# The first norm with tokens on partitions, and the first weight chunk in front of the index products

**Trace summary.** How to read it: one execution, slowest core, us unless ns; L and a number is a source line. 1 busy time by engine, 2 the same in 40 slices (tenths; PEclk the granted TensorE clock), 3 DMA queues, 4 the chain that set the end, 5 groups by cost and what they waited for, 6 DMA issues and landing times. The chain is left out here.

```text
span 1642.8 us, 37246 instructions
## 1 busy us (share of the span) xinstructions
PE 1530.5 (93%) x15430; PEld 1237.9 (75%) x15430; DVE 938.3 (57%) x1110; ACT 765.1 (47%) x957; POOL 117.5 (7%) x66
## 2 busy tenths in 40 slices
PE   5999899999999989999999999889999898999996
PEld 4998777899999989999887878865555555555553
DVE  3487524166665468755200524566877677777774
ACT  2346315334433468532113225234667566667673
POOL 0311400001342000001200000000000000000000
PEclk8999989999999999999999999999999999999998
DMA  7555465745555535542122223348999999999992
GB/s 236 170 167 180 127 198 162 249 145 164 180 183 187 188 110 165 169 155 78 54 78 77 77 84 131 101 181 320 407 408 390 349 373 409 408 408 386 408 393 113
DMA packets 197323, 360.10 MB, mean 219 GB/s; under 512 B 12221, under 2 KB 140586, under 8 KB 197034
## 3 DMA queue, kind: packets, MB, share of 16 engines
q1 hardware_dynamic: 197162, 357.82, 60.8%
HBM read 355.03 MB, written 1.05 MB: 217 GB/s over the span
## 5 line engine op out<-in xcount | busy, mean ns | idle before, releaser
L350 PE MATMUL psum<-proj_r 128*128 128x256 f32 x1472 | 367.6, 289 | 14.6 <-DVE proj_r L335 7.8
L351 PE MATMUL psum<-proj_r 128*128 128x256 f32 x1472 | 364.5, 287 | 0.0
L319 DVE TENSOR_TENSOR ring_r<-ring,proj_r 128x2048 fp32r<-128x2048 f32 x94 | 226.4, 2409 | 164.3 <-ACT proj_r L314 163.5
L350 PEld LDWEIGHTS psum<-proj_r 128*128 128x128 f32 x1472 | 288.5, 196 | 18.2 <-issue 9.0
L2272 DVE COPY ring<-proj 128x2048 f32 x189 | 226.6, 1222 | 117.0 <-POOLq L1330 66.1
L351 PEld LDWEIGHTS psum<-proj_r 128*128 128x128 f32 x1472 | 288.6, 196 | 0.1
L314 ACT ACTIVATE proj_r<-ring 128x2048 fp32r<-128x2048 f32 x93 | 177.4, 1908 | 108.8 <-PE psum L354 108.6
L1708 ACT ACTIVATE ring<-proj 128x1024 f32 x188 | 191.4, 1051 | 14.7 <-issue 11.1
L354 PE MATMUL psum<-proj_r,ring_r 128*128 128x256 f32 x1472 | 193.1, 284 | 2.7 <-DVE ring_r L319 2.6
L354 PEld LDWEIGHTS psum<-proj_r,ring_r 128*128 128x128 f32 x1472 | 184.6, 193 | 3.1 <-DVE ring_r L319 3.1
L440 PE MATMUL psum<-u,ring 128*128 128x256 f32 x512 | 125.3, 391 | 6.1 <-ACT proj L1541 6.1
(11 more groups left out here) (514 smaller groups left out, 2300.5 us busy)
## 6 DMA issues: line engine op xcount, KB each, us to landing
ring<-in_w_in SPq DMA_DIRECT2D x65, 1024.0 KB, 5.1
proj<-in_w_exp_gate SPq DMA_DIRECT2D x128, 512.0 KB, 8.1
proj<-in_w_exp_up SPq DMA_DIRECT2D x128, 512.0 KB, 10.3
proj<-in_w_exp_down SPq DMA_DIRECT2D x128, 512.0 KB, 8.7
ring<-in_w_ada SPq DMA_DIRECT2D x24, 1024.0 KB, 7.8
ring<-in_w_ffn_in SPq DMA_DIRECT2D x22, 1024.0 KB, 5.1
ring<-in_w_ffn_out SPq DMA_DIRECT2D x11, 1024.0 KB, 4.9
ring<-in_w_out SPq DMA_DIRECT2D x8, 1024.0 KB, 4.9
```

The costliest lines, as they stand in the source:

```text
L319: dve.tensor_tensor(ring_r[:, at.slot, :], ring[:, at.slot, :], self.heads[at.buffer].bitcast(F32), ALU.subtract) \
L350: pe.matmul(dst, w, xh, start=start, stop=False, skip_group_check=True)
L351: pe.matmul(dst, w, xl, start=False, stop=False, skip_group_check=True)
```

**Old kernel.**

| | before |
|---|---|
| median of 3 runs | 1645.6 us (1637.7 to 1649.51) |
| the profiled execution, its own time | 1644.59 us |
| its span in the profile | 1642.8 us |
| TensorE busy over the span | 1530.5 us (93%) |
| VectorE busy | 938.3 us (57%) |
| ScalarE busy | 765.1 us (47%) |
| mean granted TensorE clock | 0.973 |

**Task.**

```
u = x * rsqrt(mean(x * x, over the 1024 features) + 1e-6) * norm1_g
proj = u @ w_in          # the columns are taken in 17 chunks of 256, and apart from them
                         # 72 columns: 64 of the index key, 8 of the index weights
x = x + ...              # x itself is needed again for the residual
```

**Patch.** The squares of `x` are summed along the free axis on ScalarE while the tokens are still on partitions; VectorE takes the reciprocal of the roots (two columns) and scales `x` with it, into other tiles; TensorE turns the scaled `x` into PSUM. From PSUM, two tiles at a time, ScalarE writes the heads and VectorE the rests, with `norm1_g` as the scale; ScalarE then writes `u` itself. The products of the first chunk are made by the same pairs, 12 matmuls each, and come in front of the index products. The unscaled `x` is turned behind the first chunk, and copied into `h`. The loads have another order: `x`, the identity, `norm1_g`, the first chunk, the other vectors, the index columns, the second chunk, the rest of the constants, then what is left. The stage of its own that the norm had is gone, and all numbers of stages and signals behind it are lower by what was taken out.

```diff
+        x_tok, x_normed = work[:, 0:2, :], work[:, 4:6, :]
+        token_sums = small[:, 252:254]
+        turned_tile = lambda k: bank[4 + k // 2][:, k % 2 * S:(k % 2 + 1) * S]
# SP
             sp.dma_start(work[:, 0:2, :], fp["x"]...).then_inc(sig("x_loaded"), 16)
-            sp.dma_start(cst[:, :], fp["consts"]).then_inc(sig("consts_loaded"), 16)
+            sp.dma_start(ident, fp["consts"][:, 0:P]).then_inc(sig("x_loaded"), 16)
+            sp.dma_start(stage[0:KD, 0:P], flat_rows(fp["norm1_g"])).then_inc(sig("x_loaded"), 16)
+            load_first(0, 1)
             ...
+            sp.dma_start(idxw[:, :, :], ...).then_inc(sig("idxw_loaded"), 16)
+            load_first(1, 1)
+            sp.dma_start(cst[:, P:ncst], fp["consts"][:, P:ncst]).then_inc(sig("consts_loaded"), 16)
             ...
-            sp.dma_start(idxw[:, :, :], ...).then_inc(sig("idxw_loaded"), 16)
-            for first, count in ((0, 8), (8, 7), (15, 2)):
+            for first, count in ((2, 6), (8, 7), (15, 2)):
# ACT
+            act.wait_ge(*reached("root_input", 1))
+            act.activation(small[:, 250:251], small[:, 251:252], ACT.Sqrt)
+            act.wait_ge(*reached("x_loaded", 48))
+            for b in range(TB):
+                ins = act.activation(work[:, 6 + b, :], x_tok[:, b, :], ACT.Square, accum_out=token_sums[:, b:b + 1])
+            ins.then_inc(sig("squares_act_0"), 1)
+            act.wait_ge(*reached("variance_0", 1))
+            act.activation(token_sums, token_sums, ACT.Sqrt).then_inc(sig("root_0"), 1)
+            split_in.head(act, Chunk(place, 0, 0, None))
+            act.wait_ge(*reached("norm1_ready", 1))
+            for i in range(4):
+                act.wait_ge(*reached("normed_turned", i + 1))
+                for k in (2 * i, 2 * i + 1):
+                    ins = act.activation(split_in.tiles(k)[0], turned_tile(k), ACT.Copy, scale=v("norm1_g", k))
+                ins.then_inc(sig("input_heads"), 1)
+            for k in range(KD):
+                if k % 2 == 0:
+                    act.wait_ge(*reached("input_rests", INPUTS_BEFORE["u0"] + k // 2 + 1))
+                ins = act.activation(u[:, k, :], turned_tile(k), ACT.Copy, scale=v("norm1_g", k))
+            ins.then_inc(sig("u_written"), 1)
+            split_in.head(act, Chunk(place, 1, 1, None))
             act.wait_ge(*reached("x_turned", 2))
-            act.activation(h[:, :, P:S], psum[:, 2:4, :]..., ACT.Copy)
-            st.end()
-            act_norm(act, 0)
-            split_in.act_input(act, 0)
-            split_in.head(act, Chunk(place, 0, 0, None))
+            act.activation(h[:, :, P:S], psum[:, 6:8, :]..., ACT.Copy)
+            act.wait_ge(*reached("one_less_ka_ready", 1))
             act.activation(c_act, ..., ACT.Silu)
# DVE
-            dve.wait_ge(*reached("x_turned", 2))
-            dve.tensor_copy(h[:, :, 0:P], psum[:, 0:2, :]...)
+            dve.wait_ge(*reached("norm1_turned", 1))
+            dve.tensor_copy(vec[:, 0:KD], bank[2][:, 0:KD]).then_inc(sig("norm1_ready"), 1)
+            dve.wait_ge(*reached("squares_act_0", 1))
+            dve.tensor_scalar(token_sums, token_sums, 1.0 / D, 1e-6, ALU.mult, ALU.add).then_inc(sig("variance_0"), 1)
+            dve.wait_ge(*reached("root_0", 1))
+            link(dve.reciprocal(token_sums, token_sums))
+            for half in range(2):
+                for b in range(TB):
+                    ins = dve.tensor_scalar(x_normed[:, b, half * 512:half * 512 + 512], x_tok[:, b, half * 512:half * 512 + 512], token_sums[:, b:b + 1], None, ALU.mult)
+                ins.then_inc(sig("x_scaled"), 1)
+            split_in.rest(dve, Chunk(place, 0, 0, None))
+            dve.wait_ge(*reached("norm1_ready", 1))
+            for i in range(4):
+                dve.wait_ge(*reached("input_heads", INPUTS_BEFORE["u0"] + i + 1))
+                for k in (2 * i, 2 * i + 1):
+                    x_head, x_rest = split_in.tiles(k)
+                    ins = dve.scalar_tensor_tensor(out=x_rest, in0=turned_tile(k), scalar=v("norm1_g", k), in1=x_head.bitcast(F32), op0=ALU.mult, op1=ALU.subtract)
+                ins.then_inc(sig("input_rests"), 1)
             dve.wait_ge(*reached("vectors_turned", 1))
             ...
-            st.end()
-            dve_norm(dve, link, 0, lambda k: v("norm1_g", k))
-            split_in.dve_input(dve, 0)
+            dve.wait_ge(*reached("x_turned", 1))
+            dve.tensor_copy(h[:, :, 0:P], psum[:, 2:4, :]...)
+            dve.wait_ge(*reached("consts_loaded", 16))
# PE
-            pe.wait_ge(*reached("x_loaded", 16))
-            pe.wait_ge(*reached("consts_loaded", 16))
+            pe.wait_ge(*reached("x_loaded", 48))
+            pe.transpose(bank[2][:, 0:KD], stage[0:KD, 0:P], ident[0:KD, 0:KD]).then_inc(sig("norm1_turned"), 1)
+            for i in range(4):
+                pe.wait_ge(*reached("x_scaled", 1 + i // 2))
+                for k in (2 * i, 2 * i + 1):
+                    for b in range(TB):
+                        last = pe.transpose(turned_tile(k)[:, b * P:(b + 1) * P], x_normed[:, b, k * P:(k + 1) * P], ident)
+                last.then_inc(sig("normed_turned"), 1)
+            # the transposes of the vectors come here
+            at = Chunk(place, 0, 0, None)
+            pe.wait_ge(evacuated, at.linear + 1)
+            pe.wait_ge(hi_made, at.split + 1)
+            pe.wait_ge(lo_ready, at.split + 1)
+            products = columns_by(split_in, bank[at.parity])
+            for i in range(4):
+                pe.wait_ge(*reached("input_rests", INPUTS_BEFORE["u0"] + i + 1))
+                heads_by(pe, split_in, at, products[4 * i:4 * i + 4])
+                last = rests_by(pe, at, products[4 * i:4 * i + 4])
+            last.then_inc(multiplied, 1)
             for b in range(TB):
+                if b:
+                    pe.wait_ge(*reached("u_written", 1))
                 for k in range(KD):
-                    last = pe.transpose(bank[2 * b + k // 4][:, ...], x_tok[:, b, k * P:(k + 1) * P], ident)
+                    last = pe.transpose(bank[2 + 4 * b + k // 4][:, ...], x_tok[:, b, k * P:(k + 1) * P], ident)
                 last.then_inc(sig("x_turned"), 1)
-            st.end()
-            pe_norm(pe, 0, 1)
-            pe.wait_ge(*reached("u_ready", 2 * 1))
             pe.wait_ge(*reached("idxw_loaded", 16))
             ...
-            for j in range(len(FIRST)):
+            pe.wait_ge(*reached("one_less_ka_ready", 1))
+            for j in range(1, len(FIRST)):
                 at = Chunk(place, j, j, None)
                 pe.wait_ge(evacuated, at.linear + 1)
-                multiply_split(pe, split_in, at, columns_by(split_in, bank[at.parity]), halves_of(0))
+                multiply_split(pe, split_in, at, columns_by(split_in, bank[at.parity]))
```

More of the change, by code:

```diff
@@ L117 @@
 GROUPS_OF_SIGNALS = {
-    "pe_turned": [("x_turned", 2), ("vectors_turned", 1), ("v_turned", 2), ("bk_turned", 4), ("att_v_turned", 2),
+    "pe_turned": [("norm1_turned", 1), ("normed_turned", 4), ("vectors_turned", 1), ("x_turned", 2), ("v_turned", 2), ("bk_turned", 4), ("att_v_turned", 2),
                   ("y_turned", 2), ("rows_turned", 1), ("gv_turned", 2), ("gk_turned", 2), ("d_v_turned", 2)],
-    "pe_sums_of_squares": [("square_sum_0", 1), ("kk_summed", 1), ("square_sum_1", 1),
+    "pe_sums_of_squares": [("kk_summed", 1), ("square_sum_1", 1),
                            ("pair_out_made", 3), ("square_sum_3", 2), ("qk_row_sums", 1), ("head_sums", 1),
@@ L126 @@
                   ("qk_root", 1), ("head_root", 1), ("root_4", 1)],
-    "dve_variances": [("variance_0", 1), ("y_var", 2), ("variance_1", 1), ("variance_3", 2),
+    "dve_variances": [("root_input", 1), ("variance_0", 1), ("y_var", 2), ("variance_1", 1), ("variance_3", 2),
                       ("qk_var", 1), ("head_var", 1), ("variance_4", 1)],
@@ L150 @@
     "pe_before_blocks": [("scores_turned", 1), ("u_turned", 2), ("places_made", 1), ("shared_gate_made", 1), ("shared_up_made", 1), ("shared_made", 1)],
-    "dve_milestones": [("one_less_ka_ready", 1), ("token_shifted", 1), ("kk_inverse", 1), ("kk_ready", 1), ("cum_ready", 2), ("bk_ready", 2), ("ar_ready", 1), ("bonus_ready", 1),
+    "dve_milestones": [("norm1_ready", 1), ("one_less_ka_ready", 1), ("token_shifted", 1), ("kk_inverse", 1), ("kk_ready", 1), ("cum_ready", 2), ("bk_ready", 2), ("ar_ready", 1), ("bonus_ready", 1),
                        ("rates_summed", 1), ("qk_scaled", 1), ("keys_ready", 1), ("kq_decayed", 1), ("head_inverse", 1), ("experts_chosen", 1),
@@ L155 @@
                       ("gc_spread", 2), ("gain_spread", 1), ("h_turned", 1), ("routed", 1)],
-    "act_milestones": [("kidx_ready", 1), ("bonus_scaled", 1), ("eg_ready", 1), ("decay_exp", 2), ("d_v_copied", 2), ("gain_copied", 1), ("h_copied", 2), ("scores_ready", 1),
```

(85 more changed lines are left out.)

**Forecast.** The serial chain before TensorE's second chunk was taken to bound the start: first chunk at 16 us, plus 8, second turn to 27.7, index products 13, giving 40.7 against 48.1 us; gain 6 to 8 of 1645.6, so 1638.5 us, range 1630 to 1647.

**Effect.** Change in run time: -0.69%.

| | before | after |
|---|---|---|
| median | 1639.97 us (1634.86 to 1649.51, 8 runs) | 1629.32 us (1624.19 to 1633.84, 8 runs) |
| ratio, with 95% interval | | 0.9931 [0.9903, 0.9958] |
| span of the profiled execution | 1642.8 us | 1625.7 us |
| mean granted clock in it | 0.973 | 0.980 |

The kernel is 0.7% faster: about 11 us, by the interval 7 to 16. The forecast had been taken off 1645.6 us, the median of three runs; the eight runs here, with these three among them, have 1639.97 us.

What follows compares the result with a forecast made beforehand.

Steps and rivals of the forecast that it cites:

- the chain to the first products: First 48 us: a serial chain before TensorE is fully busy; when the second chunk can begin moves the whole kernel's time.
- x would be there at about 6.5 us: Start of the kernel: x, issued at 0.75 us, lands in 5.1 us, about 6.5 with the small loads behind it.
- turned from 10.7 to 14.4 us: New norm: after squares, roots and scaling, TensorE's transposes of the divided x run from 10.7 to 14.4 us.
- the second turn of x lies on the path: Behind the first chunk: x is turned again for the residual, which costs back the 3.65 us of a turn.
- the slow spell behind the index products: Behind the index products: the slow spell now falls on the second chunk, costing about 1 us.
- the shift would be kept behind: Later stages: they start when earlier ones end, so nothing behind takes up the gain of 6 to 8 us.
- the first products at 16 us: After the transposes: pairs of input tiles follow, and the first chunk starts at about 16 us.
- the first chunk 8 us: First weight chunk: 6.2 us at full clock, up to double at half clock; 8 us taken, ending at 24.
- the second turn 3.7: Behind the first chunk: the turn of the unscaled x, from chunk end at 24 to 27.7 us.
- the index products 13: Behind the second turn: index products take 13 us, to 40.7 us against 48.1 before.
- a gain of 6 to 8 us: Whole kernel: 6 to 8 us gained of 1645.6 us, from the second chunk beginning earlier.
- The rival of the prediction: Chunk, turn, index products: pair waits keep half clock, 12.4, 7.3, 17 us or more; kernel about 1650 us; no separate chance given.

**Why the time fell, and why by more than the prediction said.**

**The cause.** Before, TensorE's unbroken work began at 27.80 us with the index products, behind a norm that needed TensorE in its middle and let it wait twice, 2.64 us for the squares and 6.04 us for the divided tiles. After, this sum and these waits are gone from TensorE's path, the first weights are loaded early, and the first chunk's products begin at 14.41 us, in front of the index products. The two traces add up from there to the end of the second chunk:

| us | before | after |
|---|---|---|
| start of the unbroken products | 27.80 | 14.41 |
| index keys | 9.2 | 6.2 |
| index weights | 3.6 | 4.2 |
| first chunk | 7.5 | 5.8 |
| second turn of x | none | 1.8 |
| second chunk | 5.8 | 8.5 |
| end of the second chunk | 53.87 | 40.99 |

The start is 13.4 us earlier and the work behind it 0.5 us longer, so 12.9 us are won, and 13.0 are still there at the 17th chunk. This earlier start is the main cause of the gain. It agrees with the whole kernel's 0.9931 [0.9903, 0.9958], 7 to 16 us.

**All three parts of the change are in it, by the traces.** The new norm alone, with the old loads and the index products first, ended the second chunk at 49.21 us, a gain of 4.7 us. New loads on top of it (index still first) gave 45.21, and the chunk in front of the index as well 40.99. The new loads alone, in the kernel before, gained nothing (54.46): x was turned 3 us earlier, but the vectors then came late. The chunk in front of the index without the new loads added nothing either (49.26), for ScalarE then stood 6.69 us waiting for the first chunk, until 18.74 us, while x was turned by 16.9. The chunk came late because it was issued late: at 11.26 instead of 2.19 us, behind the constants and all small loads, which the issuing engine takes one after another, 0.25 to 0.6 us each; its way from issue to landing was 7.5 against 7.0 us. The Trainium skill, "DMA: Bandwidth & Descriptors", section "Queues, rings and completion order", says that each DMA engine takes the descriptors of a ring in their order; no run here shows that apart from the late issue.

These are ends of the second chunk, each from one trace. In the time of the whole kernel, the ratios to before are 1.0 [0.9975, 1.0026] with the old loads put back, 0.9989 [0.9966, 1.0013] with the new norm alone and 0.9944 [0.9921, 0.9966] with the index products put back in front. So the times show that without the early loads no gain is left that can be told from nothing; what the shorter norm wins by itself, and what the order of chunk and index adds, they do not separate.

**Right in the prediction:** that the chain to the first products sets the start, that x would be there at about 6.5 us (6.52) and be turned from 10.7 to 14.4 us (10.3 to 14.0), that the second turn of x lies on the path, that the slow spell behind the index products would move onto the second chunk, and that the shift would be kept behind (13.0 us at the 17th chunk).

**Wrong: the sizes of the terms from the first products on.** The mechanism held; the sum did not. The prediction had the first products at 16 us, waiting for the pairs; they came at 14.41, as the first pair was done when the vectors had been turned. It then gave the first chunk 8 us, the second turn 3.7 and the index products 13, 24.7 us in all; they took 5.8, 1.8 and 10.4, together 18.1. Against that, the spell on the second chunk cost 2.7 us instead of 1; on the first chunk of the kernel before it had cost 1.7 us (7.5 against 5.8). The turn and the index products were durations of the kernel before taken as they stood, and those held slow time: its index keys ran from 28 to 34 us mostly at a granted clock of 0.50, and its turn of x was the first work after an idle TensorE. The 8 us for the chunk were a value between 6.2 at full and 12.4 at half clock, and neither waits nor half clock came; the 6.2 itself was too much, three groups of 2.08 us that overlap to 5.8. So a gain of 6 to 8 us was forecast where 12.9 came at the start and about 11 in the whole.

**The starting point was off as well.** Of the 9.2 us between the forecast of 1638.5 us and the measured 1629.3, only 3.5 are a larger gain (10.65 against 7.1); 5.6 are the median of three runs from which the gain was taken, 1645.6 us, where eight runs of the same kernel gave 1639.97. Moved down by these 5.6 us, the range would hold the measured time. The interval of the measured gain, 7 to 16 us, does not exclude all of the forecast 6 to 8 us; that the terms gave too small a gain is shown by the traces, with 12.9 us at the second chunk. That the time fell outside the range is in the larger part bad luck with the first three runs.

**The rival of the prediction did not come.** It was that waits pair by pair keep the clock at half through chunk, turn and index products (second chunk from 53 us, about 1650 us in all). The granted clock reads 1.00 through all three, the products ran without a gap, and their durations are those of full clock: 5.8 us for the chunk, as for the second chunk before, 1.91 for the turn and 6.3 for the index keys.

**The clock is not the main cause.** Half clock left the index keys and the first chunk (together 4.65 us shorter) and came to the second chunk (2.7 us longer; the index weights were 0.6 longer): 1.3 us net in this pair of traces. The earlier start holds some clock too: the old norm's sum took 5.38 us, and 3.69 with TensorE kept busy in front of it. Even with all of both, 4.65 and 1.7 us, the half clock that the change removed comes to 6.3 of the 12.9 us, an estimate from these rows, and 3.3 us of half clock came back behind the narrow products. Keeping TensorE busy through most of the old norm's waits moved the second chunk's end by 2.2 us. The Trainium skill, "TensorE: Matmul & The Clock Gate", section "Part 1: The HAM clock gate (the "warmup" mystery)", says that the throttled state is the default and that activity lifts it. The trace agrees: 16 transposes took 3.68 us as the first work after the idle and 1.91 us as the second turn, behind a chunk.

**Open.** With the old loads alone put back, the second chunk still ended 4.6 us earlier than before, but the kernel took as long as before (1.0 [0.9975, 1.0026], at most 4.1 us faster). Its trace has 2.2 us of it left at 288 us, and half clock at 0.69 from 210 to 230 us like the kernel before (0.66), where the whole change had 1.00. Such spells vary without the change: in that stretch the kernel before had 0.91 with the new loads alone and 1.00 with TensorE kept busy in the norm, though its second chunk ended only 0.6 us later and 2.2 us earlier than otherwise; and 19 executions of the unchanged kernel had mean granted clocks of 0.967 to 0.980, the slowest 1651.1 us at 0.967, the fastest 1634.2 us at 0.980. Whether the change makes them rarer as well was not settled.

**What to carry to other kernels.**

Before a duration is moved to another place in a sum, look at the granted clock of the stretch that it was read in, and take the same operation from a stretch at the clock that is expected, if there is one. A serial start is shortened fully only when every input of the new chain is early: here the reordered loads alone won nothing, the shorter norm alone 4.7 us at the second chunk, the reordered products without the loads nothing on top of that, and all three together 12.9 us. An instruction that waits for a late transfer holds back the work behind it on its engine (ScalarE stood 6.69 us here). And a forecast taken off three runs that spread by 12 us can be off by half of the gain (5.6 us here).

**What the runs showed of the hardware.**

- The granted clock in the profile reads 1.00 from 10 to 13 us, while the transposes there ran at about half the pace of the same transposes at 20.23 us (3.68 against 1.91 us for 16). With the index products put in front of the first chunk, the index keys took 8.88 us where they take 6.32, and began at one product in 0.43 us, the pace that the kernel before had at 0.50, with a column of 1.00 from 17.8 to 28 us. In both, the column had read 1.00 from the start of the trace; until its first fall it hid slow time here.
- Products 8 columns wide cost more than their time, though TensorE has no gap in them: half clock began while the 32 records of 4.36 us ran (from 28.31 us; 31 to 34 us stand at 0.54) and stood for some 7 us, and with 4 records left the clock stayed at 1.00. In six of the seven kernels that have all 32 records, a spell began while they ran or as they ended (in the kernel before the clock reads 1.00 up to 40 us, 0.83 from 40 to 41 and 0.50 behind, with the products from 36.99 to 40.6). It was not so with the old loads put back, where the clock had been at half from 22 to 28 us, behind the wait for the first chunk, and stayed at 1.00 behind the same narrow products at 39.6 to 43.4 us.
